# The layout in which the down matrices of a routed mixture of experts are read, and the order of its last down product

## The chip, the cores and the metric

One core of a Trainium2 chip runs the whole step. The metric is the device time of one execution in microseconds (us). TensorE (PE) does the matrix products, VectorE (DVE) and ScalarE (ACT) the elementwise work, GpSimd (POOL) and SyncE (SP) issue the DMAs. Everything is float32.

## The reference

One decoder layer for 288 tokens (256 of a prompt, 32 of samples): three parallel branches (mLSTM, gated DeltaNet, attention into a memory), a gated merge, and then a mixture of 16 experts in 4 groups of 4. Only the mixture bears on this change:

```python
for gidx in range(N_GROUPS):                       # 4 groups of 4 experts
    a = jnp.einsum('td,edf->tef', t, w_exp_gate[e0:e1])      # 1024 -> 512
    u = jnp.einsum('td,edf->tef', t, w_exp_up[e0:e1])
    act = jax.nn.silu(a) * u * comb[:, gidx, :, None]
    out = out + jnp.einsum('tef,efd->td', act, w_exp_down[e0:e1])   # 512 -> 1024
```

Each expert has a gate, an up and a down matrix. A down matrix has 512 rows (the depth that is summed over) of 1024 columns. Every one of these 48 matrices has 2 MB (2,097,152 bytes), so the mixture reads 96 MB of weights once.

## The kernel before, in words

Each token's row is written to 64 slots for each of its two experts (a DRAM buffer `moe_in`); group `g` then works on the slots of its four experts. All matrices pass through four buffers of two matrices each: slots 0 to 5 of `ring` and one pair in `arena`. A pair is the gate and the up matrix of one expert, or the down matrices of two experts. `load_pair(q, p)` on SP issues pair `q` of 24 in a fixed order, six to a group (`G_PAIRS`): it waits until the last reader of the pair four places earlier is done and then issues the two DMAs. All of them go through SP's one queue (q1 in the trace). POOL issues the reads and writes of token rows, which go through the queue q0.

Gate and up matrices are read with `"(p c) n -> p c n"`: partition `p` takes 8 neighbouring rows, 16 KB that lie together in memory. Down matrices are read with `"(c p) n -> p c n"`: partition `p` takes the rows `p`, `128 + p`, `256 + p` and `384 + p`, each 4 KB. The last pair (q = 23, the down matrices of the last two experts) is issued as four DMAs: first the columns 0 to 511 of both matrices (semaphore `d_half`), then the columns 512 to 1023, so each row gives two pieces of 2 KB.

On TensorE `gate_up(e, p, g)` makes the products of an expert (lines 1424 to 1437). DVE forms `actb`, 64 slots by 512 depth, folded into two halves of 64 partitions by 256 columns. `turn_act` transposes it in two pieces of 128 columns (line 1447), ACT copies the result to `actT`, and `down(pr_, p, g)` (line 1468) multiplies it with the down matrices of two experts: for each half `nn` of the output columns a chain of four steps `c` of the depth, each for both experts `x`. Half 0 of pair 1 goes into the bank that is called ("dn", 2), half 1 into ("dn", 3). In the last group `last_group` orders TensorE's work: gate_up 0, the turning of the combine weights, gate_up 1, down 0, products back to tokens (`to_tokens`, line 1402, `to_samples`, line 1413), gate_up 2, more tokens, gate_up 3, `turn_act` 2 and 3, down 1, and the last tokens. Meanwhile POOL gathers the rows of the earlier groups (`gather_rows`, line 1726), a pair of gathers for each of three token tiles in turn, and DVE adds each pair (`add_rows`, line 2936), after which POOL issues the next pair.

Of the kernel before, what the change touches and what calls it, by code (L numbers as in the profile page):

```python
# [110 lines left out]
def build(nc, a, out):  # L111
# [105 lines left out]
    def sg(name):  # L217

        if name not in S:
            S[name] = sem(name)  # L220
        return S[name]
# [268 lines left out]
    def gslot(kind, e, g):  # L490

        return PAIR_SLOTS[pair_no(kind, e, g) % NPAIR] + ((kind == "u") if kind in "gu" else e % 2)

    def gunits(s_):

        if s_ < RING:
            return ring[:, s_:s_ + 2, :]
        return arena[:, 0:2 * PAIR_STEP].rearrange("p (a b) -> p a b", a=2)[:, :, 0:UNIT]

    def gunit(kind, e, g):  # L500

        s_ = gslot(kind, e, g)
        return ring[:, s_, :] if s_ < RING else arena[:, (s_ - RING) * PAIR_STEP:(s_ - RING) * PAIR_STEP + UNIT]
# [114 lines left out]
    def _(pe):  # L618
# [822 lines left out]
        def turn_act(e, p, g):  # L1441

            pe.wait_ge(sg("act"), (4 * p + g) * 4 + (e + 1))
            pe.wait_ge(*gtaken("aT", e, p, g))
            o = gbank("aT", e)
            for c in range(2):
                ins = pe.transpose(o[:, 128 * c:128 * c + 128], actb[:, e % 2, 128 * c:128 * c + 128], ident)
            ins.then_inc(gfull("aT", e), 1)

        def down(pr_, p, g):  # L1450

            for e in (2 * pr_, 2 * pr_ + 1):
                pe.wait_ge(*moved("aT", e, p, g))
            for nn in range(2):
                if (g, pr_, nn) == (G - 1, 1, 0):
                    pe.wait_ge(sg("d_half"), 32 * (p + 1))
                else:
                    for x in range(2):
                        pe.wait_ge(*gready("d", 2 * pr_ + x, p, g))
                    if (g, pr_) == (0, 0) and isinstance(p, int):  # L1460
                        pe.wait_ge(sg("d_first"), 32)
# [23 lines left out]
    def _(sp):  # L1485
# [26 lines left out]
        def load_pair(q, p):  # L1512
            first = isinstance(p, int)
            g, j = divmod(q, 6)
            kind, e = G_PAIRS[g][j]
            s_ = PAIR_SLOTS[q % NPAIR]
            if first and q == NPAIR:
                sp.wait_ge(sg("half_read"), 1)
                for ex in range(2):
                    src = a["w_exp_down"][0, ex].rearrange("(c p) n -> p c n", p=128)  # L1520
                    dst = gunit("d", ex, 0).rearrange("p (c n) -> p c n", c=4)
                    sp.dma_start(dst[:, 0:2, :], src[:, 0:2, :]).then_inc(sg("d_first"), 16)
                sp.wait_ge(*last_reader(0, p))
                for ex in range(2):
                    src = a["w_exp_down"][0, ex].rearrange("(c p) n -> p c n", p=128)
                    dst = gunit("d", ex, 0).rearrange("p (c n) -> p c n", c=4)
                    sp.dma_start(dst[:, 2:4, :], src[:, 2:4, :]).then_inc(ring_full[gslot("d", ex, 0)], 16)
                return
            if q >= NPAIR:
                sp.wait_ge(*last_reader(q - NPAIR, p))  # L1530
            elif not first and s_ == 2:
                sp.wait_ge(sg("passed"), p)
            elif not first:
                sp.wait_ge(*last_reader(q - NPAIR + 6 * G, p - 1))
            elif s_ == 4:
                sp.wait_ge(sg("Ss_out"), 16 * H)
            elif s_ == 6:
                sp.wait_ge(*filled(("hbT", 2)))
                sp.wait_ge(sg("kv_out"), 32)
            else:  # L1540
                for x in (s_, s_ + 1):
                    sp.wait_ge(*filled(unit_last[units[slot_before[x]][0]]))
            for kd_, ex in ((("g", e), ("u", e)) if kind == "gu" else (("d", 2 * e), ("d", 2 * e + 1))):
                if first and (q, kd_) == (0, "u"):
                    sp.wait_ge(sg("mixed"), KD)
                w = a[{"g": "w_exp_gate", "u": "w_exp_up", "d": "w_exp_down"}[kd_]][0, EG * g + ex]
                if kd_ == "d":
                    src = w.rearrange("(c p) n -> p c n", p=128)
                else:
                    src = w.rearrange("(p c) n -> p c n", p=128)  # L1550
                dst = gunit(kd_, ex, g).rearrange("p (c n) -> p c n", c=4 if kd_ == "d" else 8)
                if q == 6 * G - 1:
                    sp.dma_start(dst[:, :, 0:512], src[:, :, 0:512]).then_inc(sg("d_half"), 16)
                else:
                    sp.dma_start(dst, src).then_inc(ring_full[gslot(kd_, ex, g)], 16)
            if q == NPAIR - 1:
                sp.wait_ge(sg("x_out"), 96 * (p + 1))
                for pr_ in range(FIRST_PAIRS if first else 0, 2):
                    sp.dma_start(xg[pr_], pair_rows(xrows, pr_, 0)).then_inc(sg(f"xf{pr_}"), 16)
            if q == 6 * G - 1:  # L1560
                for ex in (2, 3):
                    src = a["w_exp_down"][0, EG * g + ex].rearrange("(c p) n -> p c n", p=128)
                    dst = gunit("d", ex, g).rearrange("p (c n) -> p c n", c=4)
                    sp.dma_start(dst[:, :, 512:1024], src[:, :, 512:1024]) \
                        .then_inc(ring_full[gslot("d", ex, g)], 16)
        def load_pairs(p):
            for q in range(6 * G):
# [1523 lines left out]
```

## Time and profile before

| what | value |
|---|---|
| median of 3 runs | 769.56 us (767.94 to 770.43) |
| the profiled execution | 768.86 us |
| its span, first to last instruction | 767.0 us |
| TensorE busy | 713.2 us, 93% |
| queue q1 (SP) | 155.52 MB, 52.4% of 16 engines' span |
| mixture, groups 0 to 3 | about 513 to 751 us of the span |

The span is the time between the first and the last instruction of the profiled execution; 1.9 us of its time lie outside of it. The shares of busy time are averages over stages with different limits. The engines' columns in the rows below say how long each engine was busy in a stretch; a DMA share of 1 means that all 16 DMA engines were busy all the time (their packets overlap a little, so it can read 1.05).

### The profile page before, as it was taken

The page shows a single profiled execution, that of the slowest core. Times are in us where ns is not written, and L with a number is a line of the kernel's source. Part 1 is how long each engine was busy: PE and PEld are TensorE (multiplying, and loading weights), DVE is VectorE, ACT ScalarE, POOL GpSimd, SP SyncE. Part 2 cuts the span into 40 slices and gives each one's busy share as a digit, 9 for nine tenths or more (in the row PEclk, how much of TensorE's full clock was granted, in tenths as well). Part 3 has the DMA queues.
Part 4 walks back from the last instruction along what each step waited for, and adds up shares of the span by engine and source line. Part 5 has one row for each costly group of instructions (what it writes and reads, how often), then busy time and mean ns, then how long its engine had stood idle before and what let it go on. Part 6 is the DMA issues. An engine that isn't in the chain of part 4 may idle for free.

```text
span 767.0 us, 10734 instructions
## 1 busy us (share of the span) xinstructions
PE 713.2 (93%) x4452; PEld 416.7 (54%) x4452; DVE 274.3 (36%) x733; ACT 164.1 (21%) x377; POOL 61.1 (8%) x91
## 2 busy tenths in 40 slices
PE   7999999999999999999999999999998977878974
PEld 3544557777656877777777775543333322323321
DVE  1241022575865651473264352151222101100335
ACT  3221221322455211321132102231000000000013
POOL 3010200010330000000010020020000000000110
PEclk9999999999999999999999999999999898999997
DMA  9983700770499521043144569487999999999991
GB/s 267 336 299 110 206 15 1 242 283 38 126 394 359 166 68 44 1 144 119 69 131 158 196 223 370 190 330 263 421 427 422 409 432 430 407 427 397 433 347 65
DMA packets 49465, 187.25 MB, mean 244 GB/s; under 512 B 5234, under 2 KB 5479, under 8 KB 45316
## 3 DMA queue, kind: packets, MB, share of 16 engines
q1 hardware_dynamic: 40064, 155.52, 52.4%
q0 software_dynamic: 9200, 30.80, 12.1%
q8 instruction: 37, 0.61, 0.3%
q10 hardware_dynamic: 148, 0.20, 0.1%
q14 instruction: 16, 0.13, 0.0%
HBM read 174.43 MB, written 16.83 MB: 249 GB/s over the span
## 4 chain that ended last, share of the span: by engine, by line
PE 76%; DMA 15%; DVE 4%; issue 2%; ACT 1%; SPq 1%; POOL 1%; DVEq 0%; ACTq 0%
PE PS L669 13%; PE PS L1017 13%; DMA arena<-in_w_exp_down 9%; PE PS L1434 8%; PE PS L1029 6%; PE PS L1468 6%; PE PS L764 5%; DMA ring<-in_w_exp_down 4%; DMA arena<-in_cache_mem_k 2%; PE PS L791 2%; PE PS L680 2%; PE PS L655 2%; PE PS L1316 2%; PE PS L750 1%; PE PS L1116 1%
## 5 line engine op out<-in xcount | busy, mean ns | idle before, releaser
L1434 PE MATMUL PS<-ring,arena 128*64 128x512 f32 x416 | 99.0, 632 | 13.6 <-issue 13.5
L1017 PE MATMUL PS<-hT,ring 128*128 128x288 f32 x384 | 102.2, 414 | 0.0
L1781 ACT ACTIVATE arena<-PS 128x512 f32<-128x512 f32 (+7 forms) x128 | 51.0, 421 | 181.5 <-PE PS L669 50.3
L1017 PEld LDWEIGHTS PS<-hT,ring 128*128 128x128 f32 x384 | 70.1, 190 | 19.6 <-issue 1.5
L1434 PEld LDWEIGHTS PS<-ring,arena 128*64 128x64 f32 x416 | 34.1, 145 | 73.5 <-issue 73.5
L669 PE MATMUL PS<-ring,hT 128*128 128x512 f32 x160 | 70.3, 596 | 0.0
L1781 ACT ACTIVATE brT<-PS 128x256 f32<-128x256 f32 (+4 forms) x37 | 15.6, 424 | 196.7 <-PE PS L1434 153.1
L764 PE MATMUL PS<-hT,ring 128*128 128x288 f32 x192 | 51.2, 422 | 1.3 <-DVE small L2347 1.3
L1029 PE MATMUL PS<-brT,ring 128*128 128x288 f32 x192 | 50.5, 412 | 0.3 <-DVE arena L2581 0.3
L669 PEld LDWEIGHTS PS<-ring,hT 128*128 128x128 f32 x160 | 29.9, 190 | 37.3 <-issue 37.3
L2993 DVE SCALAR_TENSOR_TENSOR brT<-brT,PS 128x256 f32<-128x256 f32 x16 | 6.7, 421 | 111.4 <-ACT brT L1781 111.4
L764 PEld LDWEIGHTS PS<-hT,ring 128*128 128x128 f32 x192 | 36.6, 195 | 12.7 <-issue 2.1
L1029 PEld LDWEIGHTS PS<-brT,ring 128*128 128x128 f32 x192 | 35.5, 190 | 10.8 <-issue 1.1
L669 PE MATMUL PS<-ring,arena 128*128 128x512 f32 x80 | 36.9, 618 | 0.0
L1468 PE MATMUL PS<-ring,cst 128*64 128x512 f32 x128 | 30.3, 624 | 6.5 <-DMA ring<-in_w_exp_down 4.8
L669 PEld LDWEIGHTS PS<-ring,arena 128*128 128x128 f32 x80 | 15.6, 197 | 18.8 <-issue 18.8
L2581 DVE SCALAR_TENSOR_TENSOR arena<-arena,PS 128x288 f32<-128x288 f32 x24 | 10.8, 449 | 40.6 <-PE PS L1029 40.5
L1468 PE MATMUL PS<-arena,brT 128*64 128x512 f32 x96 | 22.9, 632 | 2.4 <-DMA arena<-in_w_exp_down 2.4
L1434 PE MATMUL PS<-arena 128*64 128x512 f32 x96 | 21.3, 594 | 2.5 <-issue 2.4
L1468 PEld LDWEIGHTS PS<-ring,cst 128*64 128x64 f32 x128 | 11.0, 142 | 23.2 <-issue 20.4
L1781 ACT ACTIVATE arena<-arena 128x1024 f32<-128x1024 f32 (+3 forms) x11 | 10.3, 938 | 55.8 <-DVE arena L2785 44.5
L1781 ACT ACTIVATE ring<-PS 128x512 f32<-128x512 f32 (+1 forms) x30 | 15.5, 561 | 25.1 <-PE PS L1139 11.5
(394 smaller groups left out, 851.7 us busy)
## 6 DMA issues: line engine op xcount, KB each, us to landing
ring<-in_w_in SPq DMA_DIRECT2D x15, 2048.0 KB, 13.8
ring<-in_w_exp_gate SPq DMA_DIRECT2D x13, 2048.0 KB, 23.9
ring<-in_w_exp_up SPq DMA_DIRECT2D x13, 2048.0 KB, 25.6
ring<-in_w_exp_down SPq DMA_DIRECT2D x8, 2048.0 KB, 24.5
arena<-in_w_exp_down SPq DMA_DIRECT2D x4, 2048.0 KB, 31.5
arena<-in_w_exp_gate SPq DMA_DIRECT2D x3, 2048.0 KB, 17.6
arena<-in_w_exp_up SPq DMA_DIRECT2D x3, 2048.0 KB, 22.5
moe_in<-in_table SPq DMA_DIRECT2D x2, 2048.0 KB, 24.4
```

What stands on the lines that cost most here:

```text
L655: ins = pe.matmul(o[NS * c:NS * c + NS, 0:128], src[:, k, SEQ:T], w(k)[:, 128 * c:128 * c + 128], start=(k == 0), stop=(k == chunks - 1))
L669: ins = pe.matmul(o[0:n, :], src[:, k, t0:t0 + n], unit(name)[:, 512 * k:512 * k + 512], start=(k == 0), stop=(k == KD - 1))
L680: ins = pe.matmul(oo[t], memT[:, k, 128 * t:128 * t + 128], unit("kvK")[:, 512 * k:512 * k + 512], start=(k == 0), stop=(k == KD - 1))
L764: ins = pe.matmul(o[:, 0:T], unit(u)[:, 512 * kk + 128 * c:512 * kk + 128 * c + 128], hT[:, kk, :], start=(kk == 0), stop=(kk == KD - 1))
L791: ins = pe.matmul(o[:, 0:T], unit("xq")[:, 512 * kk + 128 * h:512 * kk + 128 * h + 128], hT[:, kk, :], start=(kk == 0), stop=(kk == KD - 1))
L1017: ins = pe.matmul(PS[:, b, 0:T], w[:, 512 * k + 128 * (c % 4):512 * k + 128 * (c % 4) + 128], hT[:, k, :], start=(k == 0), stop=(k == KD - 1))
L1029: ins = pe.matmul(o[:, 0:T], unit(("br", j))[:, D * k + 128 * c:D * k + 128 * c + 128], brT[j][:, k, :], start=(k == 0), stop=(k == H - 1))
L1316: ins = pe.matmul(bank_of(("pick", pr_, hf)), pick[pr_][0:n, t, :], h2p[0:n, t, 512 * hf:512 * hf + 512], start=(t == 0), stop=(t == 2))
L1434: ins = pe.matmul(o[64 * hf:64 * hf + 64, :], hg[:, k, 64 * e:64 * e + 64], w[:, :, 512 * k + 256 * hf:512 * k + 256 * hf + 256], start=(k ...
L1468: ins = pe.matmul(o[64 * x:64 * x + 64, :], actT[2 * pr_ + x][:, 128 * cc + 64 * hf:128 * cc + 64 * hf + 64], w, start=(c == 0), stop=(c = ...
L1781: return act.activation(o, i, f, **kw)
L2581: stt(dst, s, 1.0, o, ALU.add, ALU.mult).then_inc(freed(("mb", j, c)), 1)
```

## The change

All down matrices are now read with `"(h p c) n -> p h (c n)"`, h = 2 and c = 2: half `h` of the matrix is its rows 256h to 256h + 255, and partition `p` takes the rows 256h + 2p and 256h + 2p + 1 of it, 8 KB that lie together. So that the depth of `actT` stands in the same order, `turn_act` transposes every other column of `actb` (a stride of 8 bytes) and not 128 neighbouring ones. The last pair is split by `h` (depth), not by columns; its product moves into `last_down`, which does the first half of the depth for both column halves and then the second half for both. The number of instructions stays the same on every engine.

```diff
+    def down_rows(w, h):
+        return w.rearrange("(h p c) n -> p h (c n)", h=2, c=2)[:, h, :]
...
-                ins = pe.transpose(o[:, 128 * c:128 * c + 128], actb[:, e % 2, 128 * c:128 * c + 128], ident)
+                ins = pe.transpose(o[:, 128 * c:128 * c + 128],
+                                   actb[:, e % 2, :].rearrange("p (n c) -> p c n", c=2)[:, c, :], ident)
...
+        def last_down(p):
+            g = G - 1
+            pe.wait_ge(sg("d_half"), 32 * (p + 1))
+            for nn in range(2):
+                pe.wait_ge(*gtaken("dn", 2 + nn, p, g))
+            for hf in range(2):
+                if hf:
+                    for x in range(2):
+                        pe.wait_ge(*gready("d", 2 + x, p, g))
+                for nn in range(2):
+                    for cc in range(2):
+                        c = 2 * hf + cc
+                        for x in range(2):
+                            w = gunit("d", 2 + x, g)[:, D * c + 512 * nn:D * c + 512 * nn + 512]
+                            ins = pe.matmul(gbank("dn", 2 + nn)[64 * x:64 * x + 64, :],
+                                            actT[2 + x][:, 128 * cc + 64 * hf:128 * cc + 64 * hf + 64], w,
+                                            start=(c == 0), stop=(c == 3), skip_group_check=True)
+                    if hf:
+                        ins.then_inc(gfull("dn", 2 + nn), 1)
...
+            if (g, pr_) == (G - 1, 1):
+                last_down(p)
+                return
...
-                if kd_ == "d":
-                    src = w.rearrange("(c p) n -> p c n", p=128)
...
-                if q == 6 * G - 1:
-                    sp.dma_start(dst[:, :, 0:512], src[:, :, 0:512]).then_inc(sg("d_half"), 16)
+                if q == 6 * G - 1:
+                    sp.dma_start(dst[:, 0:2 * D], down_rows(w, 0)).then_inc(sg("d_half"), 16)
+                elif kd_ == "d":
+                    sp.dma_start(dst.rearrange("p (h m) -> p h m", h=2),
+                                 w.rearrange("(h p c) n -> p h (c n)", h=2, c=2)) \
+                        .then_inc(ring_full[gslot(kd_, ex, g)], 16)
...
             if q == 6 * G - 1:
                 for ex in (2, 3):
-                    sp.dma_start(dst[:, :, 512:1024], src[:, :, 512:1024]) \
+                    sp.dma_start(gunit("d", ex, g)[:, 2 * D:4 * D], down_rows(a["w_exp_down"][0, EG * g + ex], 1)) \
                         .then_inc(ring_full[gslot("d", ex, g)], 16)
```

TensorE at the last down product, before. The waits are semaphores: `d_half` is the first half of the last pair, `ring_full0` and `ring_full1` the second half in the two slots, `free3` and `free4` the banks ("dn", 2) and ("dn", 3) copied out.

```order
L1468 MATMUL PS<-ring,cst 64x512 [waits d_half,free3,free2]
L1468 MATMUL PS<-ring,cst 64x512 x7
L1468 MATMUL PS<-ring,cst 64x512 [waits free4,ring_full1,ring_full0]
L1468 MATMUL PS<-ring,cst 64x512 x7
L1402 MATMUL PS<-brT,arena 128x512 [waits free6,free3]
```

The same place after:

```order
L1470 MATMUL PS<-ring,cst 64x512 [waits free3,d_half,free4,free2]
L1470 MATMUL PS<-ring,cst 64x512 x7
L1470 MATMUL PS<-ring,cst 64x512 [waits ring_full1,ring_full0]
L1470 MATMUL PS<-ring,cst 64x512 x7
L1406 MATMUL PS<-brT,arena 128x512 [waits free6,free3]
```

Eight of the 16 products still stand ahead of the wait for the second half and eight behind it; the bank ("dn", 2) is finished before the wait in the first and after four of the last eight in the second.

SP at the last pairs, before. The shape is the destination's: partitions, pieces and elements of a piece.

```order
L1555 DMA arena<-in_w_exp_down 128x4x1024 [waits full4]
L1555 DMA arena<-in_w_exp_down 128x4x1024
...
L1555 DMA ring<-in_w_exp_gate 128x4096 [waits full4]
L1555 DMA ring<-in_w_exp_up 128x4096
...
L1553 DMA ring<-in_w_exp_down 128x4x512 [waits full1]
L1564 DMA ring<-in_w_exp_down 128x4x512 x2
```

And after:

```order
L1575 DMA arena<-in_w_exp_down 128x2x2048 [waits full4]
L1575 DMA arena<-in_w_exp_down 128x2x2048
...
L1579 DMA ring<-in_w_exp_gate 128x4096 [waits full4]
L1579 DMA ring<-in_w_exp_up 128x4096
...
L1573 DMA ring<-in_w_exp_down 128x2048 [waits full1]
L1587 DMA ring<-in_w_exp_down 128x2048 x2
```

No DMA changes its place or its wait; a whole down matrix has 2 pieces of 8 KB to a partition and not 4 of 4 KB, and a half of a last one has one piece of 8 KB and not four of 2 KB.

## Rows read from the trace of the kernel before

**Rows 1.** The mixture by stretches: us, engines busy (instructions), granted clock, DMA share, GB/s.
```profile
540.00:580.00 40.00, 38.91 (x186) 14.67 (x184) 8.68 (x32) 3.85 (x9) 1.60 (x3) 1.00 1.02 426
580.00:620.00 40.00, 32.83 (x144) 12.44 (x142) 5.84 (x17) 3.27 (x8) 1.61 (x3) 0.89 1.02 416
...
660.00:700.00 40.00, 33.11 (x144) 12.47 (x140) 3.92 (x9) 3.04 (x7) 1.61 (x3) 0.91 1.02 421
700.00:735.00 35.00, 30.49 (x130) 11.53 (x131) 9.52 (x23) 2.62 (x7) 3.37 (x4) 1.00 1.01 407
```

**Rows 2.** SP's issues, 530 to 580 us: start, us, what.
```profile
534.82 0.92 SPq L1555 DMA_DIRECT2D ring<-in_w_exp_down  x2
...
544.96 0.34 SPq L1555 DMA_DIRECT2D ring<-in_w_exp_gate  x1
```

**Rows 3.** The chain that ended last, 612 to 752 us: start, us, what.
```profile
589.76 27.80 DMA ring<-in_w_exp_down
...
636.17 33.22 DMA arena<-in_w_exp_down
...
678.81 34.39 DMA arena<-in_w_exp_down
...
732.08 1.66 issue
```

**Rows 4.** TensorE in order of time, 690 to 752 us: start, us, work [idle before].
```profile
701.63 7.09 PE L1434 MATMUL PS<-ring,arena 128*64 128x512 f32 x32 [1.44 <-issue]
...
713.45 7.09 PE L1468 MATMUL PS<-arena,brT 128*64 128x512 f32 x32 [0.33 <-DMA arena<-in_w_exp_down]
...
733.74 7.09 PE L1434 MATMUL PS<-ring,arena 128*64 128x512 f32 x32 [1.66 <-issue]
...
743.17 3.65 PE L1468 MATMUL PS<-ring,cst 128*64 128x512 f32 x16 [0.52 <-ACT cst L1781]
747.49 3.65 PE L1468 MATMUL PS<-ring,cst 128*64 128x512 f32 x16 [0.66 <-issue]
```

**Rows 5.** DMA of w_exp_down, issued 709 to 711 us: starts, then us to landing.
```profile
L1564 SPq DMA_DIRECT2D ring<-in_w_exp_down x2: 508/12202/23895, 709.7 to 710.3; - x2
...
DMA to landing us min/median/max: 28.8/32.1/37.1
```

**Rows 6.** Stretches in which one size of packet moved, columns as in rows 1.
```profile
599.00:609.00 10.00, 10.00 (x48) 3.98 (x46) 2.12 (x6) 0.77 (x2) 0.54 (x1) 0.89 1.03 410
638.00:654.00 16.00, 14.36 (x56) 5.25 (x58) 2.12 (x6) 0.39 (x1) 0.00 (x0) 0.79 1.00 427
735.00:742.00 7.00, 6.20 (x30) 2.27 (x26) 3.31 (x5) 0.75 (x2) 1.97 (x2) 1.00 1.05 387
```

**Rows 7.** DMA packets of 599 to 609 us.
```profile
DMA packets 1027, 4.10 MB, mean 410 GB/s; under 512 B 27, under 2 KB 27, under 8 KB 1027
```

**Rows 8.** DMA packets of 638 to 654 us.
```profile
DMA packets 468, 6.82 MB, mean 427 GB/s; under 512 B 51, under 2 KB 51, under 8 KB 51
```

**Rows 9.** DMA packets of 735 to 742 us.
```profile
DMA packets 1367, 2.71 MB, mean 387 GB/s; under 512 B 45, under 2 KB 45, under 8 KB 1367
```

**Rows 10.** TensorE's transposes of line 1447: ns min/median/max, starts.
```profile
L1447 PEld LDWEIGHTS PS<-cst,brT x32: 138/142/144, 544.8 to 742.3; 128*128 128x128 f32 x32
```

**Rows 11.** DVE and POOL in order of time, 738 to 754 us.
```profile
740.62 0.99 POOL L1726 DMA_INDIRECT hT<-moe_out,sid  x1 [0.30 <-issue]
...
747.62 1.28 DVE L2936 SCALAR_TENSOR_TENSOR arena<-arena,brT 128x1024 f32<-128x1024 f32 x1 [5.34 <-DMA hT<-moe_out,sid]
...
748.95 1.28 DVE L2936 SCALAR_TENSOR_TENSOR arena<-hT,brT,arena 128x1024 f32<-128x1024 f32 x1
...
752.24 0.69 DVE L2946 TENSOR_TENSOR arena<-arena,PS 128x512 f32<-128x512 f32 x1 [1.89 <-PE PS L1402]
```

**Rows 12.** DVE in order of time, 720 to 740 us.
```profile
735.84 1.29 DVE L2936 SCALAR_TENSOR_TENSOR arena<-arena,brT 128x1024 f32<-128x1024 f32 x1 [3.02 <-DMA hT<-moe_out,sid]
```

**Rows 13.** DMA queues, 729 to 736 us: packets, MB, share of 16 engines.
```profile
q1 hardware_dynamic: 657, 1.98, 72.2%
q0 software_dynamic: 286, 0.78, 28.6%
```

**Rows 14.** DMA queues, 568 to 584 us.
```profile
q1 hardware_dynamic: 410, 5.95, 87.1%
q0 software_dynamic: 255, 0.91, 14.0%
```

More of the change, by code:

```diff
@@ L1453, in down @@
                 pe.wait_ge(*moved("aT", e, p, g))
+            if (g, pr_) == (G - 1, 1):
+                last_down(p)
+                return
             for nn in range(2):
[L1455 to L1461, printed above, removed]
+                for x in range(2):
+                    pe.wait_ge(*gready("d", 2 * pr_ + x, p, g))
+                if (g, pr_) == (0, 0) and isinstance(p, int):
+                    pe.wait_ge(sg("d_first"), 32)
                 pe.wait_ge(*gtaken("dn", 2 * pr_ + nn, p, g))
@@ L1519, in load_pair @@
                 for ex in range(2):
-                    src = a["w_exp_down"][0, ex].rearrange("(c p) n -> p c n", p=128)
-                    dst = gunit("d", ex, 0).rearrange("p (c n) -> p c n", c=4)
-                    sp.dma_start(dst[:, 0:2, :], src[:, 0:2, :]).then_inc(sg("d_first"), 16)
+                    sp.dma_start(gunit("d", ex, 0)[:, 0:2 * D], down_rows(a["w_exp_down"][0, ex], 0)) \
+                        .then_inc(sg("d_first"), 16)
                 sp.wait_ge(*last_reader(0, p))
                 for ex in range(2):
-                    src = a["w_exp_down"][0, ex].rearrange("(c p) n -> p c n", p=128)
-                    dst = gunit("d", ex, 0).rearrange("p (c n) -> p c n", c=4)
-                    sp.dma_start(dst[:, 2:4, :], src[:, 2:4, :]).then_inc(ring_full[gslot("d", ex, 0)], 16)
+                    sp.dma_start(gunit("d", ex, 0)[:, 2 * D:4 * D], down_rows(a["w_exp_down"][0, ex], 1)) \
+                        .then_inc(ring_full[gslot("d", ex, 0)], 16)
                 return
@@ L1546, in load_pair @@
                 w = a[{"g": "w_exp_gate", "u": "w_exp_up", "d": "w_exp_down"}[kd_]][0, EG * g + ex]
-                if kd_ == "d":
-                    src = w.rearrange("(c p) n -> p c n", p=128)
-                else:
-                    src = w.rearrange("(p c) n -> p c n", p=128)
-                dst = gunit(kd_, ex, g).rearrange("p (c n) -> p c n", c=4 if kd_ == "d" else 8)
-                if q == 6 * G - 1:
-                    sp.dma_start(dst[:, :, 0:512], src[:, :, 0:512]).then_inc(sg("d_half"), 16)
-                else:
-                    sp.dma_start(dst, src).then_inc(ring_full[gslot(kd_, ex, g)], 16)
+                dst = gunit(kd_, ex, g)
+                if q == 6 * G - 1:
[4 more added lines that the diff above has]
+                        .then_inc(ring_full[gslot(kd_, ex, g)], 16)
+                else:
+                    sp.dma_start(dst.rearrange("p (c n) -> p c n", c=8), w.rearrange("(p c) n -> p c n", p=128)) \
+                        .then_inc(ring_full[gslot(kd_, ex, g)], 16)
             if q == NPAIR - 1:
@@ L1561, in load_pair @@
                 for ex in (2, 3):
-                    src = a["w_exp_down"][0, EG * g + ex].rearrange("(c p) n -> p c n", p=128)
-                    dst = gunit("d", ex, g).rearrange("p (c n) -> p c n", c=4)
-                    sp.dma_start(dst[:, :, 512:1024], src[:, :, 512:1024]) \
+                    sp.dma_start(gunit("d", ex, g)[:, 2 * D:4 * D], down_rows(a["w_exp_down"][0, EG * g + ex], 1)) \
                         .then_inc(ring_full[gslot("d", ex, g)], 16)
```

## The prediction

> **What bounds the kernel now.** I read the stretches of the mixture first, then the chain of waits, then TensorE's own order, and last the DMA packets. In the stretches from 540 to 735 us the DMA share is 1.01 to 1.02, and TensorE has gaps: 32.83 us busy of 40, then 33.11 of 40 [rows 1]. The chain of waits says the same: three DMA pieces of 27.8, 33.2 and 34.4 us make up most of it between 590 and 713 us [rows 3]. So from some 2 us after 534.8 us, where the second pair of down matrices is issued [rows 2], to the landing of the last half matrix, the mixture runs at the pace at which 16 DMA engines move the weights. SP's issues wait for TensorE, but a matrix issued at 710.3 us lands 37.1 us later, at 747.4 us [rows 5]: the queue never runs dry, and what a matrix costs is what its packets cost.
>
> At the end TensorE waits for DMA at two places that count. Gate_up 3 begins at 733.74 us after 1.66 us of waiting; the products before it had ended at 732.08 [rows 3, 4]. And the second half of the last down product begins at 747.49 us after 0.66 us of waiting [rows 4], just after the landing at 747.4. Everything behind it follows TensorE, so 747.49 sets the end.
>
> **What a packet costs.** Three stretches hold one size of packet only. From 599 to 609 us there are 1027 packets, 27 of them of a few bytes, and 4.10 MB: 4 KB each, at 410 GB/s [rows 6, 7]. From 638 to 654 us 468 packets less 51 small ones carry 6.82 MB: 16 KB each, at 427 GB/s [rows 6, 8]. From 735 to 742 us 1367 less 45 carry 2.71 MB: 2 KB each, at 387 GB/s [rows 6, 9]. The sizes are the lengths of the pieces that lie together in memory on both sides. A matrix of 2.097 MB so takes 5.42 us in 2 KB packets, 5.12 in 4 KB, 4.91 in 16 KB. One of the 16 engines handles 64, 32 or 8 packets of it, so one packet costs (5.42 - 5.12) / 32 = 9.4 ns beyond its bytes by the first pair and (5.12 - 4.91) / 24 = 8.8 ns by the second. The two agree; I take 9 ns. No 8 KB packet is in these stretches. Its bounds are the rates of its neighbours, 5.12 and 4.91 us for a matrix; with 16 packets to an engine the fit gives 5.12 - 16 x 0.009 = 4.98 us, and that is the value I take.
>
> The Trainium skill, "DMA: Bandwidth & Descriptors", section "Specifications", gives 512 B as the smallest transfer for line rate, so that 2, 4, 8 and 16 KB would all be alike. By that rule the change would be worth nothing and the time would stay at 769.6. The trace disagrees by 387 against 410 against 427 GB/s [rows 6].
>
> **The change part by part.**
>
> The down matrices of the first pair are also read in 8 KB pieces, but they are issued before it [rows 2], while TensorE has its work without waiting; nothing is gained there.
>
> Six whole pairs move in the stretch that DMA bounds: the second pair of group 0, two each of groups 1 and 2, and the first of group 3. Twelve matrices at 5.12 - 4.98 = 0.14 us are 1.7 us (2.5 at the upper bound, 0 at the lower). All six are through before the matrices of gate_up 3, so those land 1.7 us sooner.
>
> The last pair saves 5.42 - 4.98 = 0.44 us for each matrix, 0.9 us together (1.0 at the upper bound; 0.6 if the 8 KB pieces cost what 4 KB packets do). The last landing so comes 2.6 us sooner, at 744.8 us.
>
> TensorE can follow. Gate_up 3 would begin at 733.74 - 1.7 = 732.0; the products before it end 732.08 less the shift of their own chain. That chain hangs on gate_up 1, which waited 1.44 us for its data at 701.63, and on down 0, which waited 0.33 us at 713.45 [rows 4]; five or six pairs are through by then, 1.4 to 1.7 us. So they end at about 730.6. The first eight of the last 16 products then begin at 743.17 - 1.7 = 741.5 and end 3.66 us later at 745.1. The second half has landed at 744.8, the wait is gone, and the last eight begin at 745.1 and not at 747.49: 2.4 us sooner. Once this wait is gone TensorE itself is late next, behind gate_up 3's data; 0.2 us of the 2.6 saved on the queue stay unused.
>
> The other order of the last product costs nothing. Eight products stand ahead of the wait and eight behind it, as before. ("dn", 2) is finished four products of two experts later than it was, but 1.8 us (half of the 3.65 us of a half [rows 4]) before TensorE needs its copy, and ACT's copy takes 0.6. If the copy were late it would cost at most that 0.6 us. ("dn", 3) comes last in both.
>
> The transposes read `actb` with a stride of two elements. It is the operand that is loaded as weights, 142 ns a piece [rows 10]. No row shows a strided load of weights. Below, it costs nothing; above, I double it, 0.14 us a piece. The second piece is loaded beside the first one's product, so on the path stand one or two pieces of experts 2 and 3 at the end, 0.1 to 0.3 us. In the earlier groups TensorE's gaps hide it. I take zero, since a load of 128 columns is already a small part of the turn.
>
> SP issues as many DMAs in the same places, so nothing is queued behind a new wait on it.
>
> **The sum.** The profiled execution took 768.86 us, span 767.0. With 2.4 us less that is 766.5. The median of the runs is 0.7 us above the profiled execution, so I predict 767.2 us.
>
> **The rivals.**
>
> *The packets' size does not matter, or packets stay at 4 KB.* The 2 KB stretch lies beside the row gathers at the end and could be slower for that; and no 8 KB packet is in the rows. If nothing is gained the time is 769.6; if 8 KB pieces are cut at 4 KB, the last pair alone gains 0.6 us, all of it from the wait of 0.66: 769.0. Against it: gate and up matrices do move in 16 KB packets, so nothing cuts them, and the 2 KB stretch has almost nothing but the weights' packets in it.
>
> *The gathers become the bound.* Each packet of q1 is now 8 KB where it was 2 or 4, and if the engines alternate between the queues packet by packet, POOL's gathers get less. From 729 to 736 us, beside mostly 2 KB packets, q0 moved 0.78 MB of 2.76, 28% [rows 13]. Beside 16 KB packets it was 0.91 of 6.86, 13%, though it may have had no more to move [rows 14]. DVE's last pair of row additions begins at 747.62 and ends at 748.95 + 1.28 = 750.23, and the additions of the last products begin at 752.24 [rows 11]: 2.0 us of slack. Forecast, the latter is at 749.85 and the former at 750.23 - 1.7 = 748.5, so the gathers may lose 1.35 us before they decide. At a share of 20% the 0.78 MB take 9.4 us (of 415 GB/s) where they took at most 7, 2.4 us more; 1.1 us of the gain goes, 768.3 us. Against it: q1's traffic ends near 744 us and leaves the last gathers alone.
>
> *The same, and slower than before.* At a share of 13%, 55 GB/s, the gather that now ends at 735.84 [rows 12] takes 14 us, 7 more. DVE's additions after it would begin at 735.84 - 1.7 + 7 = 741.1, and by the distance of the two, 747.62 - 735.84 = 11.8 us, the last ones at 752.9, ending at 755.5. The additions that begin at 752.24 now would wait for them: 3.3 us slower than before, 772.8 us. It decides for slower once the gathers lose more than 2.0 + 1.7 = 3.7 us. Against it again: q1's stream ends before the second half of this would happen.
>
> *8 KB packets as good as 16 KB.* This is my mechanism at its upper bound: 12 x 0.21 = 2.5 us by gate_up 3, the landing far ahead of it, and the 0.66 us of wait: 3.1 us, 766.4 us.
>
> **How the numbers follow.** My forecast, the upper bound with it, has 0.68; by itself it spans 766.3 to 768.0. Packets that bring little or nothing have 0.18 (769.0 to 769.6), the gathers at a part of the gain 0.08, the slower case 0.05, and 0.01 is left for a slower reason that I don't see. The three runs of before differ by 2.5 us, so I put half a microsecond on either side. Range: 765.9 to 769.6. A measurement of this kernel tells some 0.3%, 2.3 us, from no change, and my 2.4 us lie just on it: of the 0.68 I count 0.46 as faster and 0.22 as the same. With 0.02 of the others faster by chance of the runs, faster has 0.48, slower 0.06, and the rest, 0.46, is the same.
>
> **What would show it.** Right: packets of 8 KB at 415 to 425 GB/s where only down matrices move (4.9 to 5.05 us for a matrix); gate_up 3 beginning 1.4 to 2.5 us sooner; no wait between the two halves of the last product; 3.65 us for each half as before; loads of line 1447's successor at 142 ns. Wrong: 4 KB packets, or 410 GB/s with 8 KB ones; a wait that stays ahead of the last eight products; DVE's last row additions ending after the first of the last products to the tokens; transposes' loads well over 0.28 us.

## The result, and the profile after

Over 22 runs of each kernel on the same chips the change took 764.96 us (761.38 to 767.53) and the kernel before 768.25 us (764.01 to 770.43); the ratio is 0.9963, 95% interval 0.9951 to 0.9975. The change is faster by 0.37%, 2.8 us by the ratio. The median of the kernel before was 769.56 us over the three runs that were known, and 768.25 over 22. The predicted time was 767.2 us; the measured median lies 0.9 us below the low end of the predicted range, 765.9 to 769.6.

The page of the profiled execution after, its first lines and those on DMA:

```profile
span 761.1 us, 10734 instructions
PE 707.0 (93%) x4452; PEld 415.6 (55%) x4452; DVE 274.3 (36%) x733; ACT 164.4 (22%) x377; POOL 61.2 (8%) x91
...
DMA packets 44346, 187.27 MB, mean 246 GB/s; under 512 B 5234, under 2 KB 5479, under 8 KB 36100
...
q1 hardware_dynamic: 34944, 155.52, 52.4%
```

The same 155.52 MB go through SP's queue in 34944 packets where there were 40064 before: 14 whole down matrices have 256 packets less each, the last two 768 less each, 5120 in all. The first question is whether the new packets move as forecast. Here is a stretch of the kernel after in which only down matrices moved (us, busy times, granted clock, DMA share, GB/s), and the packets in it:

```profile
653.00:663.00 10.00, 8.32 (x42) 3.73 (x42) 2.12 (x6) 0.77 (x2) 0.00 (x0) 1.00 1.02 424
```
```profile
DMA packets 549, 4.24 MB, mean 424 GB/s; under 512 B 32, under 2 KB 32, under 8 KB 32
```

549 packets less 32 small ones carry 4.24 MB: 8.2 KB each, at 424 GB/s, where the 4 KB packets had 410 [rows 6, 7]. A matrix takes 2.097 / 0.424 = 4.95 us; the forecast was 4.98.

The span is 5.9 us shorter than before's, 761.1 against 767.0, and most of that is not the change. TensorE's first product of the mixture (gate_up 0 of group 0), before, after, and in a second execution of the change that was traced later (the section on the two losses):

```profile
514.74 1.51 PE L1434 MATMUL PS<-arena 128*64 128x512 f32 x6 [0.19 <-DVE arena L2968]
```
```profile
509.50 1.94 PE L1438 MATMUL PS<-arena 128*64 128x512 f32 x8 [0.19 <-DVE arena L2991]
```
```profile
513.43 4.08 PE L1438 MATMUL PS<-arena 128*64 128x512 f32 x18 [0.19 <-DVE arena L2991]
```

Up to this product the two kernels run the same instructions, yet this one execution of the change is there 5.24 us sooner. Two rows of each trace show 3.4 us of it; first of before:

```profile
110.00:125.00 15.00, 13.68 (x128) 10.52 (x121) 6.24 (x23) 5.62 (x15) 0.00 (x0) 0.89 0.01 1
485.00:495.00 10.00, 10.00 (x39) 5.52 (x38) 1.16 (x4) 0.00 (x0) 0.00 (x0) 0.83 0.23 97
```

and of after:

```profile
110.00:125.00 15.00, 13.68 (x107) 10.52 (x106) 5.81 (x22) 6.00 (x16) 0.00 (x0) 1.00 0.01 1
485.00:495.00 10.00, 10.00 (x58) 6.16 (x57) 2.03 (x4) 2.66 (x5) 0.00 (x0) 1.00 0.28 85
```

The seventh number is the granted clock: 0.89 of 15 us and 0.83 of 10 us before, 1.00 in both after; 15 x 0.11 + 10 x 0.17 = 3.4 us lost. The rest had arisen by 44 us, where the products of the gates' small columns (line 711) begin at 44.0 us before and 42.1 after. So times inside the mixture are counted below from its own first product; by that count the two traces can be compared.

TensorE at the end of the mixture, after, in order of time:

```profile
694.84 8.78 PE L1438 MATMUL PS<-ring,arena 128*64 128x512 f32 x32 [2.81 <-issue]
...
708.02 7.09 PE L1494 MATMUL PS<-arena,brT 128*64 128x512 f32 x32
...
726.68 7.09 PE L1438 MATMUL PS<-ring,arena 128*64 128x512 f32 x32 [0.16 <-issue]
733.70 0.51 PE L1451 MATMUL PS<-cst,brT 128*128 128x128 f32 x2
735.57 0.51 PE L1451 MATMUL PS<-cst,brT 128*128 128x128 f32 x2 [1.36 <-DVE brT L3020]
736.60 8.69 PE L1470 MATMUL PS<-ring,cst 128*64 128x512 f32 x32 [0.52 <-ACT cst L1804]
```

Three things stand here beside [rows 4]. Gate_up 3 begins at 726.68 - 509.50 = 217.18 us of the mixture; before it was 733.74 - 514.74 = 219.00. That is the forecast 1.7 us, and 0.1 more. The last product is one row of 32: the wait of 0.66 us between its halves is gone. But the gap ahead of expert 3's turn is 1.36 us, where it was 1.02 in the same place before (the row below), and the last product takes 8.69 us, not 7.1.

```profile
742.22 0.44 PE L1447 MATMUL PS<-cst,brT 128*128 128x128 f32 x2 [1.02 <-DVE brT L2997]
```

The chain of waits after, from 720 us on, says where the 0.4 us come from:

```profile
720.57 11.39 DMA hT<-moe_out,sid
731.99 1.30 DVE arena L2959
733.31 1.28 DVE arena L2959
734.64 0.43 DVE brT L3016
735.09 0.43 DVE brT L3020
```

The second pair of gathers lands late and DVE adds its rows just when expert 3's activations are due; ACT had their input ready at 734.2, DVE begins them at 734.64. This is the mild form of the rival on gathers. It has a second cause: gate_up 1 had taken 8.78 us in this execution, so POOL issued this pair later than in the other two traces of the change, its second gather at 211.1 us of the mixture and not at 209.7 and 209.5. And the granted clock of the stretch in which the last product lies is 0.72, where it had been 1.00 in the last stretch before [rows 6]:

```profile
734.00:740.00 6.00, 4.12 (x14) 1.49 (x15) 1.50 (x6) 2.25 (x4) 1.97 (x2) 0.72 0.71 238
740.00:745.00 5.00, 5.00 (x26) 1.65 (x22) 2.63 (x3) 0.60 (x1) 0.00 (x0) 1.00 0.13 46
```

6 us at 0.72 are 1.7 us lost, about what the last product took longer (1.6). So in this one execution the mixture with all behind it is only 0.6 us shorter than before, 251.6 us against 252.2: 2.5 us won, 0.4 and 1.6 lost again.

### The profile page after: what moved, and what is told of

Read it like the earlier page. It is cut to its first block, busy times and chain, and to the rows that moved or that the text cites. A ratio compares the mean times of both kernels' runs of the same rounds, so it can differ in the third digit from the quotient of the medians.

```text
span 761.1 us, 10734 instructions
## 1 busy us (share of the span) xinstructions
PE 707.0 (93%) x4452; PEld 415.6 (55%) x4452; DVE 274.3 (36%) x733; ACT 164.4 (22%) x377; POOL 61.2 (8%) x91
## 3 DMA queue, kind: packets, MB, share of 16 engines
q1 hardware_dynamic: 34944, 155.52, 52.4%
q0 software_dynamic: 9200, 30.80, 12.2%
## 4 chain that ended last, share of the span: by engine, by line
PE 77%; DMA 13%; DVE 5%; issue 3%; ACT 1%; POOL 1%; SPq 0%; DVEq 0%; POOLq 0%; ACTq 0%
PE PS L673 13%; PE PS L1021 13%; PE PS L1438 10%; DMA ring<-in_w_exp_down 8%; PE PS L1033 6%; PE PS L768 5%; PE PS L1494 5%; DMA arena<-in_cache_mem_k 2%; PE PS L795 2%; PE PS L684 2%; PE PS L659 2%; PE PS L1320 2%; DMA hT<-moe_out,sid 1%; PE PS L754 1%; PE PS L1470 1%
## 5 line engine op out<-in xcount | busy, mean ns | idle before, releaser
L1438 PE MATMUL PS<-ring,arena 128*64 128x512 f32 x416 | 96.7, 620 | 14.3 <-issue 14.3
L1021 PE MATMUL PS<-hT,ring 128*128 128x288 f32 x384 | 102.1, 414 | 0.0
L768 PE MATMUL PS<-hT,ring 128*128 128x288 f32 x192 | 49.5, 411 | 1.3 <-DVE small L2370 1.3
L1033 PEld LDWEIGHTS PS<-brT,ring 128*128 128x128 f32 x192 | 35.5, 190 | 10.8 <-issue 1.1
L673 PE MATMUL PS<-ring,arena 128*128 128x512 f32 x80 | 35.2, 595 | 0.0
L1494 PE MATMUL PS<-ring,cst 128*64 128x512 f32 x96 | 23.9, 655 | 6.6 <-DMA ring<-in_w_exp_down 6.1
L2604 DVE SCALAR_TENSOR_TENSOR arena<-arena,PS 128x288 f32<-128x288 f32 x24 | 10.8, 450 | 40.6 <-PE PS L1033 40.5
L1494 PE MATMUL PS<-arena,brT 128*64 128x512 f32 x96 | 21.3, 595 | 1.7 <-DMA arena<-in_w_exp_down 1.7
L1494 PEld LDWEIGHTS PS<-ring,cst 128*64 128x64 f32 x96 | 8.5, 151 | 20.0 <-issue 19.4
```

Of the source, the lines that this page charges most:

```text
L673: ins = pe.matmul(o[0:n, :], src[:, k, t0:t0 + n], unit(name)[:, 512 * k:512 * k + 512], start=(k == 0), stop=(k == KD - 1))
L768: ins = pe.matmul(o[:, 0:T], unit(u)[:, 512 * kk + 128 * c:512 * kk + 128 * c + 128], hT[:, kk, :], start=(kk == 0), stop=(kk == KD - 1))
L1021: ins = pe.matmul(PS[:, b, 0:T], w[:, 512 * k + 128 * (c % 4):512 * k + 128 * (c % 4) + 128], hT[:, k, :], start=(k == 0), stop=(k == KD - 1))
L1033: ins = pe.matmul(o[:, 0:T], unit(("br", j))[:, D * k + 128 * c:D * k + 128 * c + 128], brT[j][:, k, :], start=(k == 0), stop=(k == H - 1))
L1438: ins = pe.matmul(o[64 * hf:64 * hf + 64, :], hg[:, k, 64 * e:64 * e + 64], w[:, :, 512 * k + 256 * hf:512 * k + 256 * hf + 256], start=(k ...
L1494: ins = pe.matmul(o[64 * x:64 * x + 64, :], actT[2 * pr_ + x][:, 128 * cc + 64 * hf:128 * cc + 64 * hf + 64], w, start=(c == 0), stop=(c = ...
```

## The experiments

Theory A: a packet costs the DMA engines about 9 ns beyond its bytes, and that, with the wait it removes at the end, is the whole gain. Its rivals: B, the last pair alone makes it; C, the size of a packet does not matter; D, products that read every other pair of columns eat up what larger packets give. E, F and G are on the two losses of the profiled execution: the low clock in the last product comes from TensorE's standing still just before (E) or has nothing to do with it (F), and the gathers' additions hold up expert 3's activations (G).

This table has each traced execution's times in us, counted from its mixture's first product, and the ratio of the timed runs to those of the kernel before. The first comparison has 22 timed runs of the changed kernel, the 1 KB kernel 4, the one without gathers 1, and each other 12.

| kernel | first product at | gate_up 3 | last product | its second half | end of span | ratio (95%) |
|---|---|---|---|---|---|---|
| before | 514.74 | 219.00 | 228.43 | 232.75 | 252.2 | 1 |
| change, first trace | 509.50 | 217.18 | 227.09 | 232.17 | 251.6 | 0.9963 (0.9951 to 0.9975) |
| change, second trace | 513.43 | 217.37 | 226.87 | 230.33 | 249.75 | 0.9991 (0.9969 to 1.0013) |
| change, third trace | 514.22 | 217.18 | 226.68 | 230.14 | 249.6 | 0.9992 (0.9974 to 1.0011) |
| whole pairs only, 8 KB | 513.12 | 218.05 | 227.49 | 230.94 | 250.4 | 0.9988 (0.9969 to 1.0007) |
| last pair only, 8 KB | 512.64 | 218.90 | 228.40 | 231.85 | 251.3 | 1.0008 (0.9983 to 1.0034) |
| last pair by depth, 4 KB | 514.27 | 219.03 | 228.46 | 231.92 | 251.4 | 0.9995 (0.9974 to 1.0017) |
| 1 KB packets | 513.30 | 230.38 | 239.87 | 243.33 | 262.8 | 1.0169 (1.0132 to 1.0206) |
| 16 KB packets, two traces | 513.25, 512.81 | 216.83, 216.83 | 226.33, 226.33 | 229.79, 229.78 | 249.2, 249.2 | 0.998 (0.9957 to 1.0003), 0.998 (0.9959 to 1.0001) |
| gap filled | 510.89 | 218.02 | 227.54 | 230.99 | 250.45 | 0.9981 (0.9962 to 1.0001) |
| no gathers | 513.10 | 215.20 | 224.71 | 229.87 | 248.4 | (one run) |

### One part alone

Whole pairs only: the last pair and its two experts' turns are put back.

```diff
+                src = (actb[:, e % 2, 128 * c:128 * c + 128] if g == G - 1 and e >= 2
+                       else actb[:, e % 2, :].rearrange("p (n c) -> p c n", c=2)[:, c, :])
...
-                    sp.dma_start(dst[:, 0:2 * D], down_rows(w, 0)).then_inc(sg("d_half"), 16)
+                    sp.dma_start(dst.rearrange("p (c n) -> p c n", c=4)[:, :, 0:512],
+                                 w.rearrange("(c p) n -> p c n", p=128)[:, :, 0:512]).then_inc(sg("d_half"), 16)
```

> Whole down matrices in 8 KB pieces as in the change, the last pair as in the kernel before (2 KB pieces, split by columns, and its two experts turned without a stride). Theory A (a packet costs 9 ns beyond its bytes): the twelve matrices that DMA paces save 0.14 us each, so gate_up 3 of the last group begins 1.7 to 1.9 us sooner, counted from the first gate_up of the mixture (219.0 us in the kernel before), the wait between the halves of the last product stays near 0.7 us, and the ratio to the kernel before is 0.9978 (1.7 us). Theory B (the gain of the change comes from the last pair alone): no change, gate_up 3 at 219.0 us.

The mixture became 1.8 us shorter, against 1.7 expected, but not by the way that was expected: gate_up 3 began 0.95 us sooner and the wait between the halves was gone as well. The rows of TensorE in this execution say why:

```profile
698.56 9.78 PE L1438 MATMUL PS<-ring,arena 128*64 128x512 f32 x32 [2.82 <-issue]
...
731.16 7.09 PE L1438 MATMUL PS<-ring,arena 128*64 128x512 f32 x32
740.60 7.09 PE L1495 MATMUL PS<-ring,cst 128*64 128x512 f32 x32 [0.52 <-ACT cst L1807]
```

Gate_up 1 took 9.78 us and not 7.09, and from there on TensorE, and not the queue, was late: gate_up 3 begins without a wait. The queue itself was ahead: the last packet of gate_up 3's matrices began at 215.2 us of the mixture, where it was 217.6 before and 215.8 to 216.0 in the three traces of the change, and the last packet of all the weights at 229.6 instead of 231.9. Some of these 2.3 us come from the gathers, which met the weights at another time: their first packet came at 215.1 us, and before at 214.2, while gate_up 3's matrices still moved. So the time saved on the queue is there, and where it shows depends on how fast TensorE runs. The ratio, 0.9988, cannot tell 1.7 us from none.

Last pair only: whole matrices (and the first pair) read as before, the last pair as in the change.

```diff
-                    sp.dma_start(dst.rearrange("p (h m) -> p h m", h=2),
-                                 w.rearrange("(h p c) n -> p h (c n)", h=2, c=2)) \
+                    sp.dma_start(dst.rearrange("p (c n) -> p c n", c=4), w.rearrange("(c p) n -> p c n", p=128)) \
```

> Only the last pair as in the change (8 KB pieces, split by depth, strided transposes for its two experts); all whole down matrices in 4 KB pieces as before. Theory A: gate_up 3 begins at 219.0 us after the first gate_up, as before; the last landing comes 0.9 us sooner, so the wait of 0.66 us between the halves is gone and that is all: 0.9991 (0.7 us). Theory B: the whole gain of the change, 0.9963.

Gate_up 3 at 218.9 us, no wait in the last product, 0.9 us in all where 0.7 was expected: theory A. B falls with it: the trace has nothing of the 1.6 to 1.8 us that the change won by gate_up 3, and the timed runs were no faster than before (1.0008, with an interval that excludes B's 0.9963). One step missed: the last packet of the weights began at 229.3 us of the mixture, 2.6 us sooner than before and not 0.9. Why is told under "The last landing".

Last pair by depth in 4 KB packets, without a strided turn:

```diff
+                    sp.dma_start(dst[:, 0:2 * D].rearrange("p (c n) -> p c n", c=2),
+                                 w.rearrange("(c p) n -> p c n", p=128)[:, 0:2, :]).then_inc(sg("d_half"), 16)
```

> Only the last pair's split by depth, in 4 KB pieces and without any strided transpose; everything else as before. Theory A: the last landing comes 0.6 us sooner by the packets (32 for 64 to an engine and matrix), the wait shrinks from 0.66 us to under 0.1: 0.9992 (0.6 us). Theory B: if the order of the last product is what counts, the whole gain of the change, 0.9963. If the column split was of use (half of the output finished early), slower than before by up to 0.6 us.

The last product of this execution is one row:

```profile
742.73 7.09 PE L1469 MATMUL PS<-ring,cst 128*64 128x512 f32 x32 [0.52 <-ACT cst L1806]
```

The wait is gone here too, 0.85 us in the mixture. That is more than the 0.66 us of standing still: before, the second half began 4.32 us after the first, and without the wait it begins 3.46 us after it, 0.86 less. The split by depth does no harm, and 4 KB is enough to remove the wait; 8 KB in the last pair buys nothing more, since the wait had no more to give.

### The size of a packet, made larger in its effect

In the change, every whole down matrix but the first pair's is cut into four DMAs of 256 columns, 1 KB to a piece:

```diff
+                    for cut in range(0, D, 256):
+                        sp.dma_start(dst.rearrange("p (c n) -> p c n", c=4)[:, :, cut:cut + 256],
+                                     w.rearrange("(c p) n -> p c n", p=128)[:, :, cut:cut + 256]) \
+                            .then_inc(ring_full[gslot(kd_, ex, g)] if cut == D - 256 else sg(f"d_part{ex // 2}"), 16)
```

> The change with its whole down matrices (all but the first and the last pair) cut into 1 KB pieces: four DMAs to a matrix, each of 256 columns. 128 packets to an engine and matrix where the change has 16. Theory A with 9 ns a packet: (128 - 16) x 9 ns = 1.0 us for each of twelve matrices, so 12.1 us slower than the change and 9.3 us slower than the kernel before (ratio 1.012), and packets of 1 KB with some 46 ns each. Rival C (the size of a packet does not matter at or above 512 B): like the change, 0.9963.

A stretch with only these packets, and its packets:

```profile
597.00:606.00 9.00, 7.85 (x42) 3.47 (x38) 1.85 (x6) 0.77 (x2) 0.54 (x1) 1.00 1.10 349
```
```profile
DMA packets 3153, 3.14 MB, mean 349 GB/s; under 512 B 95, under 2 KB 3152, under 8 KB 3152
```

3153 less 95 packets in 9 us on 16 engines are 47 ns each, 46 expected. A matrix takes 2.097 / 0.349 = 6.01 us, 1.06 more than in 8 KB packets; twelve are 12.7 us, and gate_up 3 begins 13.0 us later than in the change's second trace. The kernel is 1.7% slower than before, 13 us, where 9.3 were expected: about 11 us of it are in the mixture by the traces. The rest of the 13 us is not explained; there are only four timed runs. Each of these matrices also comes in four DMAs and not in one, which this kernel does not separate from the packets' size. Rival C is out: from 1 to 16 KB the time of a matrix is its bytes and some 9 ns for each packet of an engine.

The other direction: whole matrices in 16 KB pieces. Partition p takes four neighbouring rows, and the gate and up products of their experts read every other pair of columns.

```diff
-                    sp.dma_start(dst.rearrange("p (h m) -> p h m", h=2),
-                                 w.rearrange("(h p c) n -> p h (c n)", h=2, c=2)) \
+                    sp.dma_start(dst, w.rearrange("(p c) n -> p (c n)", p=128)) \
...
+                    wk = w[:, :, 512 * k:512 * k + 512]
+                    if (g, e // 2) in ((0, 0), (G - 1, 1)):
+                        wk = wk[:, :, 256 * hf:256 * hf + 256]
+                    else:
+                        wk = wk.rearrange("p a (m c) -> p a m c", c=4)[:, :, :, 2 * hf:2 * hf + 2]
```

> The change with the whole down matrices of all but the first and the last pair read in 16 KB pieces (partition p takes rows 4p to 4p + 3). So that the depth stands in that order, the gate and up products of their experts read their columns in pairs with a stride of four. Theory A (9 ns a packet): 8 packets to an engine for 16, 0.07 us less for each of twelve matrices, 0.9 us in all; the matrices of the last group's gate_up 2 and 3 have moved 0.9 us sooner after the mixture's first product than in the change, ratio to the kernel before 0.995, if the products themselves keep their 592 ns. Rival D (products that read every other pair of columns are slower): products of the gate_up line above 650 ns, and the kernel is not faster than the change.

The products read without harm; the line of gate_up in this kernel (ns min/median/max):

```profile
L1443 PE MATMUL PS<-ring,arena x416: 592/611/1058, 526.2 to 736.6; 128*64 128x512 f32 x139
```

The median went from 592 to 611 ns, short of the 650 that D wanted, and since DMA paces these groups it costs nothing that shows. Gate_up 3 begins at 216.83 us, 0.35 to 0.54 sooner than in the three traces of the change, and the mixture has 249.2 us. Forecast were 0.9 us: at 427 GB/s a matrix in 16 KB packets takes 4.91 us and one in 8 KB packets 4.95, so twelve save 0.5. A second comparison on another chip:

> The kernel with 16 KB pieces a second time, beside the change on the same chip. By the first look its mixture is 0.5 us shorter than the change's (249.2 against 249.75 us), so 0.5 us below the change's time; ratio to the kernel before 0.9965. If the 1.0 us of the first comparison is real, 0.996.

The mixture had 249.2 us again. The median was 765.59 beside 766.10 for the change on the same chip, and 765.31 beside 766.29 in the first comparison: below the change both times, by 0.5 and 1.0 us, which the single intervals do not settle, and neither ratio reached the 0.995 and 0.9965 expected. By the traces its mixture is the shortest of those that leave nothing out, by 0.4 to 0.5 us.

### The two losses at the end

> The change itself once more, beside the other kernels. If its two losses at the end belong to it and not to the one profiled execution, DVE again begins expert 3's activations of the last group late, behind the additions of the second pair of gathers (0.4 us), and the last product takes 8.7 us. If they don't, the mixture ends 2 to 2.6 us sooner than before, counted from its first product. Ratio to the kernel before 0.9963.

The change itself again. Neither loss came back: expert 3's turn waits 0.95 us, the last product takes 7.09, and the mixture is 2.5 us shorter than before:

```profile
730.80 7.09 PE L1438 MATMUL PS<-ring,arena 128*64 128x512 f32 x32 [1.62 <-issue]
...
739.27 0.51 PE L1451 MATMUL PS<-cst,brT 128*128 128x128 f32 x2 [0.95 <-DVE brT L3020]
740.30 7.09 PE L1470 MATMUL PS<-ring,cst 128*64 128x512 f32 x32 [0.52 <-ACT cst L1804]
```

> The change a third time, to see how far its ratio to the kernel before moves between comparisons (0.9963 and 0.9991 so far). If the packets and the lost wait are all of the gain, the mixture again ends 2.4 to 2.6 us sooner than before, counted from its first product, less 1.7 us for a stretch at a granted clock of 0.5 that falls on work at the end; the ratio is 0.997, and what is above or below it lies ahead of the mixture, where nothing was changed. If the gain is a larger one that the trace of the second look missed, 0.996 or less.

The third trace: 249.6 us, the same picture. So the losses of the first trace belong to that execution. But the median was again only 1.2 us below the kernel before's (766.10 and 767.34).

Two products of 128x256 in TensorE's gap between the turns of expert 2 and 3:

```diff
             turn_act(2, p, g)
+            pe.wait_ge(*gtaken("dn", 2, p, g))
+            for _ in range(2):
+                pe.matmul(gbank("dn", 2)[:, 0:256], ident, cst[:, 0:256], start=True, stop=True)
             turn_act(3, p, g)
```

> The change with two products of 128x256 (0.43 us each) put into TensorE's gap between the turns of expert 2 and expert 3 of the last group; their result is overwritten. Theory E (in the profiled execution of the change the last product ran at a granted clock of 0.5 for its first 3.4 us because TensorE had stood still for 1.4 us just before, and this cost 1.6 us of the gain): no stretch at 0.5 inside the last product, 7.1 us for it and not 8.7, and a time up to 1.6 us below the change's. Rival F (those stretches come at other moments of each execution and have nothing to do with this gap): the same time as the change, within 0.5 us.

The last product took 7.09 us. But it did so in the second and third traces of the unfilled change as well, so the filling proves nothing, and the median, 765.97 beside 766.29, is no different.

> The change without the gathers of the earlier groups' rows and without their additions in the last group (their part of the output is left out). Theory G (the gathers' additions hold up expert 3's activations): the turn of expert 3 begins 0.4 us sooner after gate_up 3 than in the profiled change (1.86 us there, 1.46 in the kernel before). If the gathers' packets slow the weights' as well, the second half of the last pair lands up to 2 us sooner (1.6 MB at 415 GB/s are 3.8 us, of which half move before it).

This kernel leaves out the gathers and their additions. Expert 3's turn comes 1.46 us after expert 2's, with no hold-up, as G expected. It does so in the second and third traces of the change too, with the gathers (1.45 us), so this kernel adds little to G; the first trace's own chain of waits is what shows it. And yet the last product took 8.79 us here, and the granted clock of the stretch fell:

```profile
737.82 8.79 PE L1470 MATMUL PS<-ring,cst 128*64 128x512 f32 x32 [0.52 <-ACT cst L1799]
...
737.00:743.00 6.00, 5.48 (x19) 2.08 (x20) 0.00 (x0) 1.67 (x2) 0.00 (x0) 0.72 0.01 1
```

So the low stretch does not need the longer gap that theory E put it down to: the gap was 0.96 us here, as in the two traces whose last product took 7.09 us. E falls, and F stands as far as this goes. What does set these stretches is open: in nine of the twelve traced executions one lies at about 112 to 120 us of the span and in three none does, and only two of the twelve have one in the last product. Without the gathers the last weights' packet begins at 223.9 us of the mixture, some 4 us sooner than in the change (227.5 to 227.9), more than the 2 us allowed for: it is the whole time, 3.8 us, that was reckoned for the 1.6 MB of both pairs that are left out.

## Why the prediction was right or wrong

**The level, wrong.** The step that failed is the last of the sum: 766.5 us for the profiled execution, plus 0.7 to the median of three runs, and a half microsecond on either side for the runs. The three runs of before had a median of 769.56 us and 22 have 768.25, so 1.3 of the 2.2 us by which 767.2 missed 764.96 are the anchor; from 768.25 the same gain of 2.4 us leads to 765.9, and the other 0.9 us are the gain, below. The rows show why half a microsecond was too little: the part ahead of the mixture, which is the same in both kernels, ended between 509.50 and 514.74 us in the traces. The runs themselves spread over 6 us. The range should have been built on that.

**The size of the gain, near in the mixture, not settled in the times.** By the medians of the 22 runs the change won 3.3 us, by the ratio 2.8, where 2.4 were forecast. Two further comparisons of 12 runs each gave 0.9991 and 0.9992, 0.7 and 0.6 us, with intervals that reach to 0.997; the first one's reaches to 0.9975. Weighted by the widths of their intervals, the three comparisons average 0.9975, or 1.9 us. The three traces of the change show 2.5 and 2.6 us in the mixture, and 0.6 where 2 us were lost at the end. What makes the first comparison 2 us better than the others is not shown by any trace and stays open; ahead of the mixture the kernels do the same. The change's mean granted clock was 0.980 over its 22 runs and 0.978 and 0.977 over the 12 of the other two, which points the same way but shows no cause.

**The packets, right.** 4.95 us for a matrix in 8 KB packets against 4.98; 47 ns for a 1 KB packet against 46. Six pairs ahead of gate_up 3 were to save 1.7 us: it began 1.6 to 1.8 us sooner in three traces. The Trainium skill, "DMA: Bandwidth & Descriptors", section "Specifications", gives 512 B as the smallest transfer for line rate, and by that the change would have gained nothing. The traces disagree: they show 349, 387, 410, 424 and 427 GB/s at 1, 2, 4, 8 and 16 KB.

**The wait in the last product, right.** It is gone in each of the kernels with a new last pair. It was worth 0.86 us, the 0.66 of standing still and 0.2 more: each half took 3.65 us by itself, and both in one row take 7.09, less than twice 3.65.

**The last landing, mis-sized.** It was to come 2.6 us sooner. The last packet of the weights began at 231.9 us of the mixture before and at 227.5 to 227.9 in the traces of the change, 4.1 to 4.4 us sooner, and with the new last pair alone 2.6 us sooner where 0.9 was reckoned. The missing term is the gathers, with which the weights share the engines packet by packet (below). Before, the packets of the third pair began at 227.9 us while 0.43 MB of weights had still to move in 2 KB packets, and these took 4.0 us more. With the last pair in 4 KB packets 0.41 MB were left and took 2.2 us, and in the traces of the change at most 0.1 MB was left when the pair came. None of this shortened the kernel, since TensorE was late next, as the prediction says.

**The depth split, right.** Eight products on either side, and ("dn", 2) finished late, cost nothing; the 4 KB kernel shows it by itself, as its span ends 19.5 us after the second half begins, like before's.

**The strided turn, inside its bounds.** Taken as nothing, with 142 to 284 ns as bounds for a load of weights. It is 203 ns:

```profile
L1451 PEld LDWEIGHTS PS<-cst,brT x32: 194/203/223, 539.6 to 735.7; 128*128 128x128 f32 x32
```

A turn of two pieces takes 0.51 us and not 0.44. Expert 2's is hidden, as the wait ahead of expert 3's turn is shorter by as much (0.95 for 1.02 us); expert 3's stands on the path. From gate_up 3 to the last product it is 9.50 us with the stride and 9.43 without: 0.07 us in all.

**The gathers, a rival that came true in part.** From POOL's second issue of the second pair to DVE's first addition it took 9.85 us before; with 8 KB packets in the last pair 11.4, 12.2 and 12.0 in the traces of the change, 12.1 with the last pair only, 10.8 with the gap filled and 12.3 in the 1 KB kernel; with 4 KB packets 10.6; with 2 KB packets and whole pairs of 8 KB 7.7. The packets that moved beside them show how the engines shared: here are the queues in 3 us before (730.7 to 733.7 us), and in 4 us of the change's second trace (728.4 to 732.4).

```profile
q1 hardware_dynamic: 228, 0.66, 55.6%
q0 software_dynamic: 198, 0.52, 44.8%
```
```profile
q1 hardware_dynamic: 155, 1.20, 72.4%
q0 software_dynamic: 157, 0.43, 27.4%
```

Each queue moves about as many packets as the other, so larger packets in q1 take time from q0: its share fell from 45% to 27%. That is the alternation that the rival supposed. Its place was named wrongly: not the last additions, which kept 0.8 to 2.1 us of slack in the three traces of the change (2.0 before), but expert 3's activations, which stand behind the second pair's additions in DVE's order. It decided in one trace of three, for 0.4 us, and there the gathers had also been issued 1.4 us later than in the next trace.

## What to carry to other kernels

Where the trace has stretches with one size of packet each, their rates give the cost of a packet, and with it the gain of any other layout: here 9 ns for each packet of an engine, from 1 KB to 16 KB. Count times from an event behind which the kernels differ before comparing two profiles: here 5.2 of 5.9 us lay in front of it. And before a range is put around a median of three runs, look at how far a stretch that is the same in each varies from one execution to the next.

## What was not expected of the hardware

The granted clock fell to half, the lower of its two levels (1.2 and 2.4 GHz), for short stretches, as to 0.50 from 596 to 600 us before; not all of them came in every execution of one kernel. One cost the last product 1.6 us; gate_up 1 took 9.8 us and not 7.09 in three of the traces, and where TensorE waited for DMA anyhow nothing was lost. A load of 128x128 weights with a stride of 8 bytes took 203 ns and not 142, while a moving operand read in pairs of floats out of every four took 611 ns and not 592 for 512 columns. Two busy queues alternate packet by packet (155 and 157 packets in 4 us), so large packets of one hold up the other: the row gathers took 10.8 to 12.3 us in kernels whose last pair came in 8 KB packets, and 9.85 and 7.7 us in those where it came in 2 KB.
